# The last expert product moved ahead of a combine, and the output stored in two transfers instead of eight

### Which function is being tuned?

```python
for e in range(N_EXPERTS):                       # 32 experts, hidden width 256
    hid = silu(t @ w_gate[e]) * (t @ w_up[e])
    out = out + gates[:, e:e + 1] * (hid @ w_down[e])
h = h + out
return rms_norm(h, norm_final)                   # y * rsqrt(mean(y*y) + eps) * g
```

### Which lines change?

On TensorE, the wait for the last quarter's weights and its down product now stand ahead of the third quarter's combine (and of that combine's wait for VectorE's scaled rows). The last combine stays last. Each output tile is now stored by one transfer of 512 KB whose address pattern covers all 128 partitions, instead of four of 128 KB; the final wait counts two transfers instead of eight.

```diff
-        out_rows = out[0].rearrange("(k r u) d -> u r k d", r=BLK, u=TT)
+        def out_tile(u):
+            return bass.AP(tensor=out.tensor, offset=u * D, ap=[[TT * D, BLK], [BLK * TT * D, NK], [1, D]])
...
             sp.wait_ge(rows_ready, 7)
-            for r in range(BLK):
-                sp.dma_start(out_rows[0, r], xn[NK * r:NK * (r + 1), 0, :]).then_inc(out_stored, 16)
-            sp.wait_ge(out_stored, 16 * TT * BLK)
+            sp.dma_start(out_tile(0), xn[:, 0, :]).then_inc(out_stored, 16)
+            sp.wait_ge(out_stored, 16 * TT)
...
                 act.wait_ge(xn_ready, 2 * 4 + 2)
-                for r in range(BLK):
-                    act.dma_start(out_rows[1, r], xn[NK * r:NK * (r + 1), 1, :]).then_inc(out_stored, 16)
+                act.dma_start(out_tile(1), xn[:, 1, :]).then_inc(out_stored, 16)
...
                         down_quarter(r, 512, DNB + 1)
+                        pe.wait_ge(rb_loaded, 48 + 16 * RING)
+                        down_quarter(r, 768, DNB)
                         pe.wait_ge(S.yl_done, p.k + r + 1)
                         combine_quarter(r, 512)
-                        pe.wait_ge(rb_loaded, 48 + 16 * RING)
-                        down_quarter(r, 768, DNB)
```

### What does the profiler show before the change?

How to read it: one execution, slowest core, us unless ns; L and a number is a source line. 1 busy time by engine, 2 the same in 40 slices (tenths; PEclk the granted TensorE clock), 3 DMA queues, 4 the chain that set the end, 5 groups by cost and what they waited for, 6 DMA issues and landing times.

```text
span 701.8 us, 13335 instructions
## 1 busy us (share of the span) xinstructions
PE 629.7 (90%) x5591; PEld 408.4 (58%) x5591; DVE 192.3 (27%) x495; ACT 137.4 (20%) x303; POOL 193.3 (28%) x228
## 2 busy tenths in 40 slices
PE   8999999999999998989798889999999579959683
PEld 6888888877556555656363654457564255425331
DVE  3234324155222023102123770235303002202002
ACT  3111323232021011110114511122211002102013
POOL 1001030250699997880781000030001000000001
PEclk9999999999998999898899999997999979989897
DMA  9996996795988999999999479965899999999993
GB/s 304 344 342 134 343 263 206 277 413 204 412 320 342 405 423 422 417 423 420 421 394 394 151 245 422 421 254 217 310 424 419 422 420 420 413 420 422 409 389 92
DMA packets 88163, 243.75 MB, mean 347 GB/s; under 512 B 28164, under 2 KB 59172, under 8 KB 64420
## 3 DMA queue, kind: packets, MB, share of 16 engines
q1 hardware_dynamic: 86708, 237.50, 88.5%
q0 software_dynamic: 992, 4.78, 1.7%
q10 hardware_dynamic: 400, 0.57, 0.3%
HBM read 238.62 MB, written 4.22 MB: 346 GB/s over the span
## 4 chain that ended last, share of the span: by engine, by line
PE 74%; DMA 16%; ACT 2%; POOL 2%; DVE 1%; issue 1%; SPq 1%; DVEq 0%; POOLq 0%
DMA ring<-in_moe_w_up 14%; PE ps L2121 13%; PE ps L1817 8%; PE ps L2448 8%; PE ps L1951 6%; PE ps L2164 5%; PE ps L2210 5%; PE ps L1820 4%; PE ps L1878 4%; DMA ring<-in_moe_w_down 2%; PE ps L1797 2%; PE ps L1947 2%; PE ps L2013 2%; PE ps L2002 1%; PE ps L1918 1%
## 5 line engine op out<-in xcount | busy, mean ns | idle before, releaser
L2121 PE MATMUL ps<-ring,xg 128*32 128x256 f32 x1536 | 108.0, 405 | 25.7 <-DMA ring<-in_moe_w_up 25.7
L2121 PEld LDWEIGHTS ps<-ring,xg 128*32 128x32 f32 x1536 | 57.8, 117 | 68.8 <-issue 43.8
L2164 PE MATMUL ps<-ring,hidT 128*32 128x512 f32 x456 | 60.4, 619 | 6.0 <-DMA ring<-in_moe_w_down 2.1
L2210 PE MATMUL ps<-y_sb,pickT 128*128 128x512 f32 x124 | 57.4, 604 | 4.4 <-DVE y_sb L1561 2.8
L1817 PE MATMUL ps<-xnT,ring 128*128 128x256 f32 x256 | 57.7, 381 | 0.8 <-ACT xnT L978 0.8
L2448 PE MATMUL ps<-ring,yT 128*128 128x512 f32 x128 | 55.6, 594 | 0.9 <-ACT yT L1161 0.9
L1817 PEld LDWEIGHTS ps<-xnT,ring 128*128 128x128 f32 x256 | 47.8, 190 | 8.4 <-DVE qk L1287 1.0
L1522 DVE TENSOR_TENSOR hid<-sg,ps 128x256 f32<-128x256 f32 (+1 forms) x18 | 7.2, 399 | 149.4 <-ACT sg L1078 135.8
L932 POOL TENSOR_TENSOR xh<-x,normw 128x1024 f32<-128x1024 f32 x1 | 2.4, 2356 | 157.9 <-DVE x L1517 157.9
L1951 PE MATMUL ps<-pick,xn 128*128 128x256 f32 x192 | 44.0, 382 | 0.0
L2448 PEld LDWEIGHTS ps<-ring,yT 128*128 128x128 f32 x128 | 24.1, 190 | 30.5 <-issue 30.5
(11 more groups left out here) (405 smaller groups left out, 967.8 us busy)
## 6 DMA issues: line engine op xcount, KB each, us to landing
ring<-in_moe_w_up SPq DMA_DIRECT2D x56, 1024.0 KB, 16.5
ring<-in_moe_w_down SPq DMA_DIRECT2D x51, 1024.0 KB, 15.5
ring<-in_moe_w_gate SPq DMA_DIRECT2D x43, 1024.0 KB, 12.2
ring<-in_attn_w_qkv SPq DMA_DIRECT2D x11, 1024.0 KB, 11.7
ahead_gu<-in_moe_w_gate SPq DMA_DIRECT2D x8, 1024.0 KB, 16.1
ring<-in_ssm_w_out SPq DMA_DIRECT2D x8, 1024.0 KB, 12.4
ahead_gu_next<-in_moe_w_gate SPq DMA_DIRECT2D x7, 1024.0 KB, 21.9
ring<-in_moe_w_down SPq DMA_DIRECT2D x12, 512.0 KB, 11.3
```

The costliest lines, as they stand in the source:

```text
L2121: ins = mm(ps[CAP * h:CAP * (h + 1), GUB, F * half:F * (half + 1)], p.xg[:, c, CAP * (ROUND * r + h):CAP * (ROUND * r + h + 1)], w, start= ...
L2164: ins = mm(ps[CAP * h:CAP * (h + 1), DNB + b, :], hidT[:, r, j, CAP * h:CAP * (h + 1)], w, start=(j == 0), stop=(j == FT - 1), tile_positi ...
L2210: ins = mm(ps[:, u, :], p.pickT[rows, r, tt * P:(tt + 1) * P], y_sb[rows, r, 512 * b:512 * (b + 1)], start=(r == 0 and not (p.layer and p. ...
```

### How long did it take before?

| | |
|---|---|
| median of three runs | 704.33 us |
| profiled execution: span from first to last instruction | 701.8 us |
| TensorE busy | 629.7 us (90%) |
| VectorE / ScalarE / GpSimd busy | 192.3 / 137.4 / 193.3 us |
| DMA, mean over the span | 347 GB/s |
| loads of the last quarter's down weights issued | from 678.5 us on |
| last combine's end at the squares on ScalarE | 691.59 us |
| first normed rows of tile 0 written, DVE L1261 | 694.18 us |
| first store issued, tile 0 / tile 1 | 694.99 / 695.67 us |

### Faster or slower?

Change in run time: +0.95%.

| | before | after |
|---|---|---|
| median of the timed runs | 704.54 us (703.34 to 705.34, 4 runs) | 713.05 us (709.22 to 714.77, 4 runs) |
| span of the profiled execution | 701.8 us | 710.3 us |
| first combine (L2210, now L2211) begins | 684.53 | 685.48 |
| first normed rows (L1261, now L1262) begin | 694.18 | 693.43 |
| from there to the end of the span | 7.6 us | 16.9 us |

The kernel became slower: the ratio is 1.0095, with a 95% interval of 1.006 to 1.013. The profiled execution after the change took 712.02 us, 1.7 us more than its span.

What follows compares the result with a forecast made beforehand. Most of the kernel was taken as bound by TensorE and the weight loads, its last 15 us as one chain. Gains of 1.05 + 1.1 = 2.15 us took 704.33 to about 702.1 us, range 700.9 to 703.8.

Steps and rivals of the forecast that it cites:

- The order of the products: Down products at the tail: with both products first, two VectorE waits of 0.61 us vanish, gaining about 1.15 us, net 0.95 to 1.15.
- The wait for the last weights: Before the last quarter's down product: weights wanted at 687.5 land at 686.6 to 687.7, a wait of 0 to 0.2 us.
- The store: Output stores at the end: one issue per tile queues all bytes early, gaining 0.7 to 1.5 us, 1.1 likely.
- The strongest way to the other side: Output store: outer dimension 4 dealt to fewer DMA engines, half rate, 8.8 us against about 5.2, time about 707; slower 0.07.

Runs made afterwards that it cites:

- the alternating order: Both products ahead of both combines, eight 128 KB stores, SyncE issuing blocks 0, 2, 1, 3 and ScalarE 2, 0, 3, 1; ratio 0.9987 twice to the kernel before.

### Why was the prediction wrong?

The main cause of the outcome: **each output tile was now stored by a transfer whose outermost dimension is 4, and such a transfer ran on 4 of the 16 DMA engines.** The output needed 16.9 us from the first normed rows to the end of the span, where it had needed 7.6, with the DMA engines 25% busy in the mean for 11.5 us of it. Each DMA engine that takes part in a transfer is read from the completion write that it leaves: patterns with outermost dimension 2, 4, 8 and 16 left 2, 4, 8 and 16 of them per transfer and took 24.3, 16.9, 10.8 and 6.6 us (one trace each; in the three besides 4 the output's rows stand in another order). With the new store put alone on the old kernel the time rose to 715.56 us from 706.12, ratio 1.0157 (1.0111 to 1.0203); with the new order of the products alone the ratio was 0.9995 (0.9964 to 1.0025).

This is what the Trainium skill states in "DMA: Bandwidth & Descriptors", section "Why a DMA increments its semaphore by 16 and not by 1": the number of engines is the largest one up to 16 that divides the slowest dimension of both access patterns, as the instruction carries them. By that rule the old transfers (32 rows on both sides) get 16, the new ones (128 partitions on one side, 4 on the other) 4; the traces agree at 2, 4, 8, 16, 32 and 128. Two patterns written with 4 and 8 outermost, whose dimensions join into one run of 128 rows, left 16 completion writes per transfer; whether the instruction carried them joined, no trace shows.

Step by step:

- **The order of the products.** Forecast as a gain of 0.95 to 1.15 us, against waits of 0.61 us twice. Right in mechanism, too small in size. The last combine was forecast to begin 3.27 us after the start of the third quarter's product (1.07 + 1.07 + 1.13), where it had been 4.42. Already the terms given for 4.42 (two products of 1.07, a combine of 1.13, two waits of 0.61) add up to 4.49: the record of a block runs 0.07 us past the start of the block behind it (the third quarter's combine's from 688.12 to 689.25, with the next product from 689.18 on). Joined blocks save more. A second block of the same size added 0.86 us to the first, to the products (1.07 to 1.93) as to the combines (1.13 to 1.99): matmuls overlap, one record of the product lasts 385 ns in the mean, and a block that stands alone has the end of its last one for itself. The combines so began 1.86 us after the products (687.39 to 689.25) and not 2.14. The first square on ScalarE began 1.60 us after the combines' start and before the change 0.73 us after that of the last combine, so the last combine lay 0.87 us behind the first and not 1.13: 1.86 + 0.87 = 2.73 in place of 3.27. From the first combine to the first normed rows the gain in the traces was 9.65 - 7.95 = 1.70 us.
- **The wait for the last weights.** Forecast 0 to 0.2 us; the trace shows 0.2 us. Right.
- **The store.** Forecast as a gain of 0.7 to 1.5 us: with one issue per tile all bytes are queued early, so that the work ends near 699.9 in place of 700.6. This step failed. It took the DMA engines' busy time (0.62 x 3.0 + 0.96 x 2.5 = 4.3 us) as work that any number of issues would spread over all 16, while the number of engines depends on the pattern: the share after the change was 0.25. The reason given for a gain, that four issues hold back the queue, did not carry it either. With a pattern of 128 rows of 4 KB (the output's rows in another order) one transfer per tile ran on 16 engines, and the stretch from the first normed rows to the end was 5.9 us, 1.7 less than before, ratio 0.9951 (0.9923 to 0.9979) together with the new order. But eight transfers that took every fourth partition in place of blocks of 32 needed 6.0 us, with the queue held for 2.91 us. What fell was the time of a packet, from 266 ns to 162 or 164: the 4.3 us were 256 packets of 266 ns on 16 engines, and with packets of 164 ns they are 2.6. They were no fixed amount of work.
- **The strongest way to the other side** named this very cause, fewer engines for an outer dimension of 4. It was priced at half the rate, 8.8 us and 707 in all, and "slower" was given 0.07. It was a quarter of the engines, and the transfers took longer than 256 rows of 4 KB over 4 engines at 159 ns would, which are 10.2 us: from the first output packet to the last completion were 14.06 us. The first tile's 128 packets took 245 ns in the mean and the second's 159, together 12.9 us on 4 engines.
- **The balance.** 9.3 us lost in the store less 1.7 gained in the order are 7.6 us, or 1.1% of 704.5. The measured ratio of 1.0095 with 1.006 to 1.013 holds it. The rest of the 8.5 us between the two profiled spans, 0.95 us, is there already at the first combine (684.53 and 685.48), ahead of anything that the change touches.

What stays open: why the first tile's transfer ran at 47 to 57 GB/s while it was alone, and why the second's first packet came 5.1 us after the first tile's, although it was issued 0.7 us behind it. The four engines did not stand idle in that time (share 0.25); the first tile's packets were long, above 300 ns in the mean in the first microsecond, and 159 ns at its end. With outermost dimension 16, 8 and 2 the second transfer came 1.8, 3.5 and 4.9 us behind, with the plain pattern 1.3: it grows as the engines get fewer, down to four. No run shows what holds the second one back.

### What carries over to other kernels?

Before eight transfers are folded into two, look at the outermost dimension of both patterns, not at the bytes: where it was 4 and couldn't be joined with the next, four engines did the work of transfers of 512 KB. Count the completion writes per transfer and look at the DMA share in the trace; a steady 0.25 with nothing else running was the pattern here and not a bandwidth limit. Folding by itself gained next to nothing (6.0 us in eight transfers, 5.9 in two, with partitions chosen so that packets are short); the choice of partitions gained 1.1 us. And where a tail is a chain of small blocks on one engine, blocks that stand alone are dearer than joined ones by their run-out: 0.28 us for the pair of products and 0.27 us for the pair of combines here.

### What did the runs show of the hardware that was not expected?

- **Transfers of 32 adjacent partitions had longer packets than transfers of every fourth partition, both on 16 engines.** Eight transfers of 32 adjacent partitions: 4 KB packets of 266 to 269 ns in the mean; eight transfers of every fourth partition: 162 ns. In the stretch 697 to 701 us of the kernel with the new order alone the engines were 86% busy at 213 GB/s, in 693.8 to 698.0 of the plain pattern (128 x 1024) 60% busy at 240 GB/s, although the last 0.8 us of this stretch had no more output packets:

```profile
697.00:701.00 4.00, 0.00 (x0) 0.00 (x0) 0.27 (x1) 0.20 (x1) 0.00 (x0) 0.51 0.86 213
```

```profile
693.80:698.00 4.20, 0.00 (x0) 0.00 (x0) 0.00 (x0) 0.00 (x0) 0.00 (x0) 0.50 0.60 240
```

  A high busy share was thus no sign that the engines were at their rate. Spreading alone was not enough: with outermost dimension 16 the partitions are spread as well, and the packets took 210 ns in the mean. The Trainium skill, "SBUF — State Buffer", section "Door 1: The DMA port swizzle", has 32 adjacent partitions reach half of the 16 ports, and partitions 64 and up the other half. The factor of 1.65 in packet time and the gain from the alternating order (269 to 220 and 236 ns) agree with that; no run shows the ports themselves.
- **A pattern that was written with outermost dimension 4 or 8, but whose dimensions join into one run, was stored on 16 engines** (32 completion writes for two transfers, 5.9 and 5.6 us).
- **The spread of the runs.** 29 runs of the kernel before lay between 700.42 and 710.92 us. One profiled execution had TensorE at 0.50 of its clock over 6.8 us of the tail; the first combine, wholly within them, took 1.80 us longer (3.78 in place of 1.98), more than the whole gain of the new order.
